# One split of a core's own x for keys, queries and pooling, with the input norm's weights folded into the query and pooling weights

## The chip, the cores and the metric

The kernel runs on the 8 cores of one Trainium2 chip, one program on all of them, with no exchange between the cores. The metric is the device time of the slowest core in microseconds: median of 3 runs 431.29 us (430.66 to 431.53).

## The reference

One encoder block in float32 on 2048 tokens of width 1024, with 16 learned meta tokens prepended:

```
h = rmsnorm(x, norm_mix);  q, k, v, u = split(h @ w_in)     # 512, 128, 128, 512 columns
q, k = rope(rmsnorm(q, q_norm)), rope(rmsnorm(k, k_norm))   # 8 query heads, 2 key heads of 64
attn = rmsnorm(softmax(q k / 8) v, attn_out_norm)
pool = rmsnorm(per-group map(window mean(u) - u), pool_scale)  # windows 2, 4, 8, 16
x = x + concat(attn, pool) @ w_out
x = x + (silu(h2 @ w_gate) * (h2 @ w_up)) @ w_down          # h2 = rmsnorm(x, norm_ffn)
out = rmsnorm(x, norm_final), meta tokens dropped
```

## The kernel before

Each core owns 256 tokens. It computes queries, pooling and the FFN for them alone, and keys and values for all 2064 tokens. Every product of float32 operands is made of three matmuls of rounded parts (`matmul3`): hi x hi, hi x lo and lo x hi. So each operand is split first: ScalarE (ACT) writes the rounded hi (`split_hi`, line 65), and VectorE (DVE) or GpSimd (POOL) subtracts it from the source to give lo. The 1/rms of a token is applied after the projections; the weight of the input norm, `g_in`, is applied per row of the contraction, as a scale in the split.

Each engine's program is an order written out by hand, with semaphores between engines; DMAs are issued in order by the sync engine (SP). The projection stage, the first 100 us, goes like this.

- The core's own x, with the 16 meta tokens and a halo of 8 tokens on each side, is `x_own`, 8 k-tiles of 128 x 288, loaded in four parts of two k-tiles. It is split twice. `split_raw(i)` splits a part unscaled into the rooms of the x ring (`rounded` slots 0 and 1, `x_lo` slots 0 and 1) and the meta tokens into a room in `k_st`; these feed `own_keys_values(k)` on TensorE (PE) against `wkv_hi`, `wkv_lo`, which carry `g_in`. Later `split_own(k)` splits each k-tile again, scaled by `g_in`, into `xo_hi` and `xo_lo`; these feed `queries(k)` and, after the pairs, `pool_input(k)`. The query weights (`split_q(k)`, 8 pieces of 128 x 512) and the pooling weights (`split_u(k)`, 8 pieces) are split unscaled.
- After the own tokens TensorE runs `queries(0..7)` (6 matmuls of 512 columns each) with `own_sums` behind the second, then the seven pairs of 128-token tiles of the other cores, `keys_values(i, j)`, tiles 2 to 15 (24 matmuls of 256 columns for a tile). Pair i's tiles are split by ACT (`split_x(t)`, 128 x 1024); the lo of the even tile is DVE's, that of the odd one POOL's. Tile 2 (`CT`) uses the x ring's slot 0, which the own tokens held, so ACT waits for `kv_done` 3 before it.
- POOL's queue: three folds of `x_squares`, four small `fill` and `query_fill`, the key and query gains (four multiplications on `rope`, which wait for the first rope load and for `ident`), then `split_x(CT + 1)`, `key_add`, and so on.
- The sums of squares of the other tokens are ACT's `square(n)` on rows of `x_tok`, counted in `ss_done`. SP's `load_tokens(n)` waits, from n = 6 on, for `ss_done` n - 2. All later loads of x (`load_x(3)` and on) stand behind it in SP's order.
- The stage ends with `split_u(0)` and `q_high(0, 0)` on ACT (the hi of the first turned queries), for which TensorE's `first_tail` and first chunk of scores wait. Then `pool_input(k)` alternates on TensorE with the first chunks of scores. The pooling weights come through four buffers, `qu_raw`; `load_u(k)` for k of 4 and on waits until the lo of piece k - 4 is written.
- After that come the attention (4 steps), the output projection and the FFN, which the diff does not touch.

## Time and profile before

| | |
|---|---|
| median of 3 runs | 431.29 us |
| the profiled execution | 431.52 us |
| its span on the slowest core (core 6) | 429.7 us |
| spans of cores 0, 1, 2, 3 | 428.8, 428.3, 428.5, 428.5 us |
| spans of cores 4, 5, 7 | 429.1, 429.0, 427.5 us |
| TensorE, DVE, ACT, POOL busy | 96%, 70%, 61%, 42% of the span |
| read from HBM | 61.57 MB |

The span is the time from a core's first to its last instruction; 1.8 us of the execution lie around the longest span. The profile below is that of core 6 unless it says otherwise. An engine's busy share is a mean over stages with different limits, so what an edit is worth is read from its own stage: which wait ended last there.

### The profile page before, as it was taken

The page shows a single profiled execution, that of the slowest core. Times are in us where ns is not written, and L with a number is a line of the kernel's source. Part 1 is how long each engine was busy: PE and PEld are TensorE (multiplying, and loading weights), DVE is VectorE, ACT ScalarE, POOL GpSimd, SP SyncE. Part 2 cuts the span into 40 slices and gives each one's busy share as a digit, 9 for nine tenths or more (in the row PEclk, how much of TensorE's full clock was granted, in tenths as well). Part 3 has the DMA queues.
Part 4 walks back from the last instruction along what each step waited for, and adds up shares of the span by engine and source line. Part 5 has one row for each costly group of instructions (what it writes and reads, how often), then busy time and mean ns, then how long its engine had stood idle before and what let it go on. Part 6 is the DMA issues. An engine that isn't in the chain of part 4 may idle for free.

```text
span 429.7 us, 7564 instructions; the slowest of 8 cores (427.5 to 429.7 us)
## 1 busy us (share of the span) xinstructions
PE 411.0 (96%) x2932; PEld 376.8 (88%) x2932; DVE 301.2 (70%) x432; ACT 260.4 (61%) x449; POOL 180.3 (42%) x158
## 2 busy tenths in 40 slices
PE   8798999899999999989999999999999999999993
PEld 7677999897777777756999999999999999999993
DVE  3699999786858777669999755555655565555542
ACT  3876677866778787799657544444444444444441
POOL 0388896593868596576433221112111211121101
PEclk9999999999999999999999999999999999999996
DMA  7894999459100000002454655556655565551002
GB/s 207 280 322 141 300 320 317 159 131 309 39 0 2 0 1 2 0 2 84 161 153 170 226 189 195 177 177 190 196 177 177 186 194 186 171 185 51 0 2 98
DMA packets 20596, 63.11 MB, mean 147 GB/s; under 512 B 3024, under 2 KB 3920, under 8 KB 19536
## 3 DMA queue, kind: packets, MB, share of 16 engines
q1 hardware_dynamic: 20128, 62.36, 45.1%
q8 instruction: 23, 0.38, 0.4%
q10 hardware_dynamic: 432, 0.27, 0.2%
q14 instruction: 13, 0.11, 0.1%
HBM read 61.57 MB, written 1.05 MB: 146 GB/s over the span
## 4 chain that ended last, share of the span: by engine, by line
PE 65%; DVE 9%; ACT 8%; DMA 7%; issue 6%; POOL 4%; SPq 0%; DVEq 0%; ACTq 0%; POOLq 0%
PE ps L70 16%; PE ps L71 16%; PE ps L72 16%; DMA x_own<-in_x_own 3%; PE ps L807 3%; PE ps L808 3%; PE ps L777 2%; PE ps L823 2%; DMA ws_raw<-in_x_rest 2%; PE ps L824 2%; PE ps L825 2%; DMA x_tok<-in_x_tok 2%; ACT rounded L65 2%; DVE p_lo L358 1%; PE ps L1001 1%
## 5 line engine op out<-in xcount | busy, mean ns | idle before, releaser
L653 POOL TENSOR_TENSOR silu<-silu,rs 128x256 f32<-128x256 f32 x22 | 31.0, 1409 | 149.4 <-ACT silu L1282 149.4
L358 POOL TENSOR_TENSOR p_lo<-probs,p_hi 128x512 fp32r<-128x512 f32 x32 | 43.5, 1362 | 30.7 <-ACT p_hi L65 30.1
L65 ACT ACTIVATE rounded<-ws_raw 128x1024 fp32r<-128x1024 f32 (+1 forms) x35 | 35.9, 1032 | 33.3 <-PE ps L72 30.1
L1102 ACT ACTIVATE probs<-ps 128x512 f32<-128x512 f32 (+1 forms) x68 | 40.9, 601 | 18.1 <-PE ps L808 17.2
L65 ACT ACTIVATE p_hi<-probs 128x512 fp32r<-128x512 f32 (+1 forms) x68 | 42.4, 630 | 0.0
L70 PE MATMUL ps<-wkv_hi,rounded 128*128 128x256 f32 x128 | 37.0, 289 | 4.8 <-DVE wkv_lo L1317 3.2
L358 DVE TENSOR_TENSOR p_lo<-probs,p_hi 128x512 fp32r<-128x512 f32 x32 | 26.2, 821 | 16.5 <-ACT p_hi L65 16.4
L72 PE MATMUL ps<-wkv_hi,x_lo 128*128 128x256 f32 x128 | 35.8, 280 | 0.0
L71 PE MATMUL ps<-wkv_lo,rounded 128*128 128x256 f32 x128 | 35.7, 279 | 0.0
L65 ACT ACTIVATE k_st<-ws_raw 128x1024 fp32r<-128x1024 f32 x19 | 20.1, 1060 | 24.5 <-PE ps L72 24.5
L1497 DVE TENSOR_TENSOR v_hi<-ws_raw,v_hi 128x1024 fp32r<-128x1024 f32 x18 | 25.0, 1388 | 11.8 <-ACT v_hi L65 11.8
L1497 DVE TENSOR_TENSOR k_st<-ws_raw,k_st 128x1024 fp32r<-128x1024 f32 x19 | 23.3, 1225 | 13.6 <-ACT k_st L65 13.5
L65 ACT ACTIVATE v_lo<-ws_raw 128x1024 fp32r<-128x1024 f32 x18 | 19.1, 1061 | 22.4 <-PE ps L72 22.4
L1497 DVE TENSOR_TENSOR rounded<-ws_raw,rounded 128x1024 fp32r<-128x1024 f32 x18 | 23.1, 1286 | 13.0 <-ACT rounded L65 13.0
L65 ACT ACTIVATE v_hi<-ws_raw 128x1024 fp32r<-128x1024 f32 x18 | 19.1, 1060 | 21.5 <-PE ps L72 21.5
L1497 DVE TENSOR_TENSOR w_over_u<-ws_raw,v_lo 128x1024 fp32r<-128x1024 f32 x17 | 21.9, 1289 | 12.2 <-ACT v_lo L65 12.2
L1454 DVE TENSOR_REDUCE mx<-ps 128x1 f32<-128x1024 f32 x24 | 28.9, 1217 | 2.1 <-PE ps L777 2.0
L70 PEld LDWEIGHTS ps<-wkv_hi,rounded 128*128 128x128 f32 x128 | 24.2, 189 | 6.4 <-DVE wkv_lo L1317 4.0
L823 PE MATMUL ps<-p_hi,v_hi 128*128 128x512 f32 x64 | 26.2, 410 | 1.6 <-DVE p_lo L358 0.9
L807 PE MATMUL ps<-q_hi,k_st 128*128 128x512 f32 x64 | 26.1, 408 | 1.3 <-ACT probs L1102 1.3
L808 PE MATMUL ps<-q_lo,k_one 65*128 65x512 f32 x64 | 25.4, 396 | 0.0
L825 PE MATMUL ps<-p_lo,v_hi 128*128 128x512 f32 x64 | 25.3, 395 | 0.0
(307 smaller groups left out, 1532.3 us busy)
## 6 DMA issues: line engine op xcount, KB each, us to landing
ws_raw<-in_w_stream SPq DMA_DIRECT2D x74, 512.0 KB, 3.6
ws_raw<-in_x_rest SPq DMA_DIRECT2D x7, 1024.0 KB, 9.6
x_tok<-in_x_tok SPq DMA_DIRECT2D x12, 512.0 KB, 8.6
qu_raw<-in_w_qu SPq DMA_DIRECT2D x12, 256.0 KB, 8.8
x_own<-in_x_own SPq DMA_DIRECT2D x4, 288.0 KB, 10.6
q_raw<-in_w_kv SPq DMA_DIRECT2D x1, 1024.0 KB, 7.1
ws_raw<-in_w_qu SPq DMA_DIRECT2D x4, 256.0 KB, 14.5
ws_raw<-in_x_tok SPq DMA_DIRECT2D x2, 512.0 KB, 9.5
```

Of the source, the lines that this page charges most:

```text
L65: return act.activation(hi, src, ACT.Copy, scale=scale)
L70: pe.matmul(out, st_hi, mv_hi, start=start, stop=False)
L71: pe.matmul(out, st_hi, mv_lo, start=False, stop=False)
L72: return pe.matmul(out, st_lo, mv_hi, start=False, stop=stop)
L358: subtract(dst[keys_of, n % RING, :], probs[keys_of, n % P_RING, :], p_hi[keys_of, n % RING, :].bitcast(F32), ALU.subtract).then_inc(pool_ ...
L653: pool.tensor_tensor(silu[:, f % 2, :], silu[:, f % 2, :], rs2[:], ALU.mult).then_inc(scaled_done, 1)
L807: pe.matmul(ps[0:r, bank, :], high, q_hi[:, g, :], start=True, stop=False)
L808: pe.matmul(ps[0:r, bank, :], one, q_lo[:, g, :], start=False, stop=True).then_inc(scored, 1)
L823: pe.matmul(ps[:, bank, :], m.v_hi[0:r, g, kt, :], hi, start=kt == 0, stop=False)
L825: pe.matmul(ps[:, bank, :], m.v_hi[0:r, g, kt, :], lo, start=False, stop=False).then_inc(valued, 1)
L1102: act.activation(probs[0:r, n % P_RING, :], ps[0:r, 4 + (g + kt) % 2, :], ACT.Exp, scale=SCALE).then_inc(exp_done, 1)
L1497: dve.tensor_tensor(w_lo[w % HI], m.w_raw[:, w % RAW, :], w_hi[w % HI].bitcast(F32), ALU.subtract).then_inc(w_lo_done, 1)
```

## The change

- `split_raw` goes. `split_own(i)` now takes a whole part of `x_own` (two k-tiles, 128 x 576), unscaled, into `xo_hi` and `xo_lo`, and is used for keys and values, queries and pooling alike.
- The query weights are split with the scale `g_in` (on DVE a `scalar_tensor_tensor` in the place of a `tensor_tensor`). The pooling weights are first scaled in place by a new ACT instruction, `scale_u(k)`, and then split as before.
- The scales of the pooling weights stand in ACT's order one or more places ahead of their splits: 0 ahead of `split_u(0)` and `q_high`, 1 behind it, 2 ahead of the last `head_norm`, 3 ahead of `split_u(2)`, 4 and 5 ahead of `split_u(4)` and the last `key_hi`, 6 and 7 one piece ahead.
- Tile 2's split moves: on ACT ahead of `split_q(6)`, `split_q(7)`, without its wait for `kv_done`; on DVE behind `split_q(5)`. ACT's split of tile 3 stays behind `split_q(7)`. POOL waits for `x_lo_even` 1 before its lo of tile 3.

```diff
@@ gpsimd
             gains(1, CT, CT + 3)
+            pool.wait_ge(x_lo_even, 1)
             split_x(CT + 1)
@@ tensor: queries, pool_input, own_keys_values
-                pe.wait_ge(xo_lo_done, k + 1)
...
-                    pe.wait_ge(xo_lo_done, KT)
...
-                    pe.wait_ge(raw_lo_done, k // PART + 1)
+                    pe.wait_ge(xo_lo_done, k // PART + 1)
...
-                    hi, lo = (meta_hi[:, k, :], meta_lo[:, k, :]) if i else (x_hi[:, j, k, :], x_lo[:, j, k, :])
-                    last = matmul3(pe, kv_room(i, j), hi, lo, halves(wkv_hi[:, k, :]), halves(wkv_lo[:, k, :]),
+                    c0 = columns(tiles(i)[j]).start
+                    c = slice(c0, c0 + tokens_of(i))
+                    last = matmul3(pe, kv_room(i, j), xo_hi[:, k, c], xo_lo[:, k, c], halves(wkv_hi[:, k, :]), halves(wkv_lo[:, k, :]),
@@ scalar
-            def split_own(k):
-                split_hi(act, xo_hi[:, k, :], m.x_own[:, k, :], g_in[:, k:k + 1]).then_inc(xo_hi_done, 1)
...
-            def split_raw(i):
+            def split_own(i):
                 act.wait_ge(own_in[i], 16)
-                split_hi(act, own_room(x_hi, i), part(m.x_own, i)[:, :, 0:OWN].rearrange("p k (s n) -> p s k n", s=CT))
-                split_hi(act, part(meta_hi, i), part(m.x_own, i)[:, :, OWN:OWN + META]).then_inc(raw_hi_done, 1)
+                split_hi(act, part(xo_hi, i), part(m.x_own, i)).then_inc(xo_hi_done, 1)
...
-                split_hi(act, wq_hi[k % WQ_RING], wq_raw[k]).then_inc(wq_hi_done, 1)
+                split_hi(act, wq_hi[k % WQ_RING], wq_raw[k], g_in[:, k:k + 1]).then_inc(wq_hi_done, 1)
+
+            def scale_u(k):
+                act.wait_ge(qu_in[k % QU_RING], 16 * (k // QU_RING + 2))
+                act.activation(qu_raw[:, k % QU_RING, :], qu_raw[:, k % QU_RING, :], ACT.Copy, scale=g_in[:, k:k + 1]).then_inc(u_scaled, 1)
 
             def split_u(k):
-                act.wait_ge(qu_in[k % QU_RING], 16 * (k // QU_RING + 2))
...
+                act.wait_ge(u_scaled, k + 1)
                 split_hi(act, wu_hi[k % U_RING], qu_raw[:, k % QU_RING, :]).then_inc(u_hi_done, 1)
...
-                if t == CT:
-                    act.wait_ge(kv_done, 3)
...
-            split_own(0)
             split_q(0)
             own_squares(OWN_PARTS - 1)
             for k in range(1, WQ_RING + 2):
-                split_own(k)
                 split_q(k)
             own_square_sums()
-            split_own(6)
-            split_own(7)
+            split_x(CT)
             split_q(6)
             split_q(7)
-            split_x(CT)
             split_x(CT + 1)
...
                 if i == PAIRS - 1:
                     split_u(1)
+                    scale_u(2)
                 head_norm(i)
...
                 if i == PAIRS - 2:
+                    scale_u(0)
                     split_u(0)
                     q_high(0, 0)
+                    scale_u(1)
...
+            scale_u(3)
             split_u(2)
             key_hi(PAIRS - 2)
             split_u(3)
+            scale_u(4)
+            scale_u(5)
             split_u(4)
             key_hi(PAIRS - 1)
             for k in range(5, KT):
+                if k + 1 < KT:
+                    scale_u(k + 1)
                 split_u(k)
@@ vector
-                dve.tensor_tensor(wq_lo[k % WQ_RING], wq_raw[k], wq_hi[k % WQ_RING].bitcast(F32), ALU.subtract).then_inc(wq_lo_done, 1)
...
-                dve.scalar_tensor_tensor(xo_lo[:, k, :], m.x_own[:, k, :], g_in[:, k:k + 1], xo_hi[:, k, :].bitcast(F32),
-                                         ALU.mult, ALU.subtract).then_inc(xo_lo_done, 1)
+                dve.scalar_tensor_tensor(wq_lo[k % WQ_RING], wq_raw[k], g_in[:, k:k + 1], wq_hi[k % WQ_RING].bitcast(F32),
+                                         ALU.mult, ALU.subtract).then_inc(wq_lo_done, 1)
...
-            def split_raw(i):
-                dve.wait_ge(raw_hi_done, i + 1)
...
+            def split_own(i):
+                dve.wait_ge(xo_hi_done, i + 1)
+                dve.tensor_tensor(part(xo_lo, i), part(m.x_own, i), part(xo_hi, i).bitcast(F32), ALU.subtract).then_inc(xo_lo_done, 1)
...
-            for k in range(WQ_RING + 2):
-                split_own(k)
+            for k in range(6):
                 split_q(k)
-            split_own(6)
-            split_own(7)
-            split_q(6)
-            split_q(7)
             split_x(CT)
+            for k in range(6, KT):
+                split_q(k)
             key_mults(0)
```

## Rows read from the trace of the kernel before

**Rows 1.** Timeline of TensorE: start us, us, line, operation, shapes, [idle before <-releaser].

```profile
22.00 0.40 PE L72 MATMUL ps<-rounded,xo_lo 128*128 128x512 f32 x1
...
23.39 0.50 PE L70 MATMUL ps<-rounded,xo_hi 128*128 128x512 f32 x1 [0.98 <-DVE rounded L1308]
...
33.71 0.40 PE L72 MATMUL ps<-x_lo,xo_lo 128*128 128x512 f32 x1
35.56 0.39 PE L70 MATMUL ps<-wkv_hi,rounded 128*128 128x256 f32 x1 [1.45 <-DVE x_lo L1329]
```

**Rows 2.** Timeline of DVE, same columns.

```profile
21.42 1.91 DVE L1308 TENSOR_TENSOR rounded<-qu_raw,rounded 128x512 fp32r<-128x512 f32 x1
...
30.25 5.26 DVE L1329 TENSOR_TENSOR x_lo<-ws_raw,rounded 128x1024 fp32r<-128x1024 f32 x1 [0.17 <-ACT rounded L65]
...
46.56 1.22 DVE L1329 TENSOR_TENSOR x_lo<-ws_raw,rounded 128x1024 fp32r<-128x1024 f32 x1
```

**Rows 3.** Timeline of POOL: the first gain, and the lo of tile 3.

```profile
30.09 0.45 POOL L504 TENSOR_TENSOR rope<-rope,g_qk 128x128 f32<-128x128 f32 x1
...
32.04 2.39 POOL L493 TENSOR_TENSOR x_lo<-ws_raw,rounded 128x1024 fp32r<-128x1024 f32 x1
```

**Rows 4.** Timeline of ACT from the last query to the first scores.

```profile
34.21 2.01 ACT L65 ACTIVATE rounded<-ws_raw 128x1024 fp32r<-128x1024 f32 x2 [2.26 <-PE ps L72]
36.99 0.46 ACT L1083 ACTIVATE sdh<-ssh 128x4 f32<-128x4 f32 x2 [0.78 <-DVE ssh L1359]
...
38.32 1.04 ACT L1060 ACTIVATE x_tok<-x_tok 128x1024 f32<-128x1024 f32 x1
...
75.74 1.06 ACT L1060 ACTIVATE x_tok<-x_tok 128x1024 f32<-128x1024 f32 x1 [1.29 <-DMA x_tok<-in_x_tok]
...
80.90 0.58 ACT L65 ACTIVATE q_hi<-ps 128x512 fp32r<-128x512 f32 x1
...
87.21 0.58 ACT L1070 CAST k_st<-ps 64x512 fp32r<-64x512 f32 x1 [1.01 <-PE ps L731]
```

**Rows 5.** Timeline of SP: loads of w_qu 6 and 7, rope, x, x_tok.

```profile
9.94 1.46 SPq L382 DMA_DIRECT2D ws_raw<-in_w_qu  x2
11.45 4.27 SPq L421 DMA_DIRECT2D rope<-in_rope  x2
15.76 2.58 SPq L417 DMA_DIRECT2D ws_raw<-in_x_rest  x1
...
27.01 12.79 SPq L408 DMA_DIRECT2D x_tok<-in_x_tok  x2
```

**Rows 6.** Share of the 16 DMA engines in two stretches: us, PE busy, clock, DMA share, GB/s.

```profile
40.00:42.00 2.00, 2.00 (x19) 1.00 0.17 16
...
48.00:56.00 8.00, 7.90 (x65) 1.00 0.94 305
```

**Rows 7.** Groups of ACT by form, 0 to 93 us: busy us, mean ns | idle before.

```profile
L65 ACT ACTIVATE rounded<-qu_raw 128x512 fp32r<-128x512 f32 x10 | 6.1, 624 | 2.8 <-DMA qu_raw<-in_w_qu 2.8
...
L65 ACT ACTIVATE xo_hi<-x_own,g_in 128x288 fp32r<-128x288 f32 x8 | 4.1, 522 | 0.0
L65 ACT ACTIVATE wkv_hi<-q_raw,g_in 128x256 fp32r<-128x256 f32 x8 | 3.6, 495 | 3.5 <-DMA q_raw<-in_w_kv 3.5
```

**Rows 8.** What TensorE of core 4 waited for, to 120 us: us, times, longest.

```profile
PE ps L70 <- DVE rounded L1308: 0.5, 1, 0.5
```

**Rows 9.** DMA issues, us to landing: w_qu 6 and 7, first rope, second x_rest.

```profile
ws_raw<-in_w_qu SPq DMA_DIRECT2D x2, 256.0 KB, 16.3
...
rope<-in_rope SPq DMA_DIRECT2D x1, 320.0 KB, 16.5
...
ws_raw<-in_x_rest SPq DMA_DIRECT2D x1, 1024.0 KB, 15.6
```

**Rows 10.** Loads of pooling weights, us to landing: whole page, then 81 to 90 us.

```profile
qu_raw<-in_w_qu SPq DMA_DIRECT2D x12, 256.0 KB, 8.8
...
qu_raw<-in_w_qu SPq DMA_DIRECT2D x4, 256.0 KB, 2.7
```

More of the change, by code:

```diff
@@ L155, in layer @@
         x_hi = m.rounded[:].rearrange("p s (k n) -> p s k n", k=KT)
-        meta_hi, meta_lo = (m.k_st[:, 0, h * P:(h + 1) * P].rearrange("p (k n) -> p k n", n=META) for h in range(2))
         x_squares = x_tok[:].rearrange("p t n -> p (t n)")[:, 0:KT * XO]
@@ L222, in layer @@
         xo_hi_done, xo_lo_done = sem("p_xo_hi_done"), sem("p_xo_lo_done")
-        raw_hi_done, raw_lo_done, wkv_hi_done, wkv_lo_done = (sem("p_raw_hi_done"), sem("p_raw_lo_done"), sem("p_wkv_hi_done"),
-                                                              sem("p_wkv_lo_done"))
+        wkv_hi_done, wkv_lo_done = sem("p_wkv_hi_done"), sem("p_wkv_lo_done")
         own_folds = sem("p_own_folds")
         wq_hi_done, wq_lo_done, q_used = sem("p_wq_hi_done"), sem("p_wq_lo_done"), sem("p_q_used")
+        u_scaled = sem("p_u_scaled")
         u_hi_done, u_lo_first, u_lo_done, u_used = sem("p_u_hi_done"), sem("p_u_lo_first"), sem("p_u_lo_done"), sem("p_u_used")
@@ L329, in sums @@
             return x[0:tokens_of(i), i % 2, 0:len(tiles(i)) * KV]
-        def own_room(x, i):
-            return x[:, 0:CT, i * PART:(i + 1) * PART, :]
         def part(x, i):
@@ L1175, in _ @@
             for i in range(OWN_PARTS):
-                split_raw(i)
+                split_own(i)
                 for k in range(i * PART, (i + 1) * PART):
@@ L1307, in split_q @@
                 dve.wait_ge(wq_hi_done, k + 1)
-                dve.tensor_tensor(wq_lo[k % WQ_RING], wq_raw[k], wq_hi[k % WQ_RING].bitcast(F32), ALU.subtract).then_inc(wq_lo_done, 1)
-            def split_own(k):
-                dve.wait_ge(xo_hi_done, k + 1)
-                dve.scalar_tensor_tensor(xo_lo[:, k, :], m.x_own[:, k, :], g_in[:, k:k + 1], xo_hi[:, k, :].bitcast(F32),
-                                         ALU.mult, ALU.subtract).then_inc(xo_lo_done, 1)
+                dve.scalar_tensor_tensor(wq_lo[k % WQ_RING], wq_raw[k], g_in[:, k:k + 1], wq_hi[k % WQ_RING].bitcast(F32),
+                                         ALU.mult, ALU.subtract).then_inc(wq_lo_done, 1)
             def split_kv(k):
@@ L1318, in split_kv @@
                                          ALU.mult, ALU.subtract).then_inc(wkv_lo_done, 1)
-            def split_raw(i):
-                dve.wait_ge(raw_hi_done, i + 1)
-                dve.tensor_tensor(own_room(x_lo, i), part(m.x_own, i)[:, :, 0:OWN].rearrange("p k (s n) -> p s k n", s=CT),
-                                  own_room(x_hi, i).bitcast(F32), ALU.subtract)
-                dve.tensor_tensor(part(meta_lo, i), part(m.x_own, i)[:, :, OWN:OWN + META], part(meta_hi, i).bitcast(F32),
-                                  ALU.subtract).then_inc(raw_lo_done, 1)
+            def split_own(i):
+                dve.wait_ge(xo_hi_done, i + 1)
+                dve.tensor_tensor(part(xo_lo, i), part(m.x_own, i), part(xo_hi, i).bitcast(F32), ALU.subtract).then_inc(xo_lo_done, 1)
             def split_x(t):
@@ L1559, in _ @@
             for i in range(OWN_PARTS):
-                split_raw(i)
+                split_own(i)
                 for k in range(i * PART, (i + 1) * PART):
                     split_kv(k)
-            for k in range(WQ_RING + 2):
-                split_own(k)
+            for k in range(6):
                 split_q(k)
-            split_own(6)
-            split_own(7)
-            split_q(6)
-            split_q(7)
             split_x(CT)
+            for k in range(6, KT):
+                split_q(k)
             key_mults(0)
```

## The prediction

> **What bounds the kernel now.** I read the views in this order: the spans of all cores, the timelines of the engines to 45 us, the waits, the DMA share by stretches, and the chain of waits from 34 to 101 us. From 100 us on TensorE hardly waits and nothing there is edited, so the gain or loss has to be made before.
>
> TensorE's timeline has two holes that the change touches. Steps within the queries are 0.23 us from start to start. Between 22.00 and 23.39 one query piece is late: 1.39 - 0.23 = 1.16 us, and the first step after the hole takes 0.11 longer, together about 1.26 us. Between the last query at 33.71 and tile 2 at 35.56 the hole is 1.85 - 0.23 = 1.6 us [rows 1]. The first comes from a DVE subtract of 1.91 us in the place of 0.68 (the same instruction uncontended), the second from DVE's lo of tile 2, 5.26 us in the place of 1.2 [rows 2]. That one starts 0.16 us after POOL has begun its gains; POOL then runs five instructions end to end, until 32.04 + 2.39 = 34.43, and DVE ends one normal duration later, at 35.5 [rows 2, 3]. It is so on all eight cores.
>
> The third thing to see is that TensorE does not alone set the end of the stage. SP stands at 27.01 for 12.8 us [rows 5], because the second load of that row waits for `square(3)`, which ACT reaches at 38.32 [rows 4]. So the DMA engines are at 0.17 in 40 to 42 us, and at 0.94 from 48 us on [rows 6], and near that until 79. At 75.74 ACT waits for rows of `x_tok`, and is then busy without a break up to `q_high` at 80.90 [rows 4], for which TensorE waits. What is won before 35 us reaches the end only as far as it moves `square(3)` and with it the stream of loads.
>
> **The change part by part.**
>
> *Own x once.* Gone from ACT are eight 128x288 splits of 0.52 us and four small ones [rows 7]; DVE loses as many. At the last waited-for own part one instruction of each engine goes, against 64 more elements at 0.84 ns: 0.1 us earlier for TensorE, my estimate. Before 16 us the stage waits for loads of weights and x, and nothing moves. TensorE has the same matmuls.
>
> *Scale in the query weights.* A scaled 128x256 split takes 0.495 and one of 288 0.522, so 0.84 ns for an element; a scaled 128x512 is 0.495 + 256 x 0.84 ns = 0.71 against 0.62 unscaled [rows 7]. Eight times 0.09 is 0.7 us of ACT, hidden, since ACT waits for TensorE between the query pieces.
>
> *The hole at 22 us.* Between the own part and query piece 1 DVE had two scaled subtracts of xo_lo that are gone; one of them and piece 1 were stretched by POOL's folds. Now piece 1 starts near 19.6, waits for at most one fold of 1.45 us and is there by 21.7, before 22.1. The hole of 1.26 closes. On core 4 the idle time there is 0.5 in the place of 0.98 [rows 8], so 0.8 closes.
>
> *Tile 2 earlier.* Its x is loaded at 22 and ACT splits it at about 24.3 (behind `own_square_sums`), DVE's lo starts near 25.4 and ends near 26.6, beside POOL's tiny fills. It can't meet the gains: the first rope load lands at 11.45 + 16.5 = 27.95 [rows 5, 9]. Query piece 6 follows at 27.4 and piece 7, whose weights land between 26.2 and 27.7 (9.94 + 16.3, or 1.46 later) [rows 5, 9], at 28.3; TensorE wants them at 29.7 and 31.1. The new wait of POOL is over by then; behind it stands POOL's lo of tile 3, done by 32.5, wanted at 35.3. The hole of 1.6 closes. TensorE is at tile 2 by 0.1 + 1.26 + 1.6 = 3.0 us earlier, at 32.6.
>
> *How much of it reaches the end.* `square(3)` stands behind the split of tile 4 (34.21, released by the last query) and behind a wait of 0.78 for key sums that were late because DVE was held [rows 4]. The last query ends 0.1 + 1.26 = 1.36 earlier; tile 4's x is there at 15.76 + 15.6 = 31.4 [rows 5, 9]. With the 0.78 gone `square(3)` is 2.1 us earlier; on core 4 it is 0.1 + 0.8 + 0.78 = 1.7. The DMA engines idle before that point, so the stream restarts as much earlier, and as it is saturated afterwards it lands as much earlier. Small holes in the stream between 44 and 51 us also close, since DVE is early: 0 to 0.8, I take 0.3. DVE's lo of tile 6 at 46.56 [rows 2], with which TensorE was level, moves by about 3 and does not hold it up.
>
> *Scaling the pooling weights.* `scale_u(0)` is new between the last `deviations` and `q_high`, on an ACT that is busy there: 0.71, and 0.03 for the wait of `split_u(0)` on it, 0.74 us on the path. `scale_u(1)` to `(3)` fall into 1.2 us in which ACT waited. `scale_u(5)` makes ACT wait for a reload before `split_u(4)` and the last `key_hi`: issued near 84.1, 2.7 us to landing [rows 10], 0.6 later through the shifted `split_u(1)`, then three instructions of 0.5 to 0.7: the last `key_hi` ends near 89.2 in the place of 87.8 [rows 4]. DVE takes its lo at 88.94 now, so its queue of maxima slips by 0.3, of which TensorE feels 0 to 0.3, I take 0.15. The two last scales delay ACT's copies of keys by 1.6 us against 3.5 us of waiting before the first exp: hidden.
>
> Sum on core 6: 2.1 + 0.3 - 0.74 - 0.15 = 1.5; on core 4: 1.7 + 0.3 - 0.89 = 1.1. Their spans, 429.7 and 429.1, become 428.2 and 428.0, so 1.5 us come off the execution's 431.52: 430.0. The profiled run lies 0.23 above the median of 431.29, so I say 429.9.
>
> **A rule weighed.** DVE's 5.26 us passed over five POOL instructions, not one [rows 2, 3]. The Trainium skill, SBUF — State Buffer, "Who interferes with whom", says that DVE and GpSimd share a port pair that whoever is first holds for one whole instruction. By that rule a DVE subtract loses at most one POOL instruction (0.6 us among the gains), and the first rival below would cost nothing; by the row it can lose the whole run of them. I keep the row, as a rival.
>
> **The rivals.**
>
> *Query piece 7 is held in tile 2's place.* If POOL has its fills done and the rope is there before DVE starts on piece 7 (26.3 to 27.7; the rope's landing leaves a margin of only 0.3 us on core 6), POOL runs four gains (2.07 us) and, with tile 3's hi ready in time, its lo (2.39) end to end. Piece 7 is then ready 5.1 us after the first gain, at 33.0, against 31.1: TensorE waits 1.3 to 1.9. `square(3)` then moves by 0.3 to 0.8, less 0.9 for the scales: no change, 431.4. For it speaks that the same hold stood on all cores; against it that DVE's piece should be first, and that the folds at 19.6 let DVE in after each.
>
> *The stream does not move.* If the DMA engines, and not SP's wait, set when the loads land (for instance since loads issued at 38 queue behind the tail of those before), ACT at 75.74 stays, and only the scales' cost and the closed holes are left: 431.3. Against it: 0.17 share in 40 to 42 [rows 6].
>
> *More reaches the end.* All of TensorE's 3.0 and DVE's lead reach `q_high`: 3.0 - 0.9 = 2.1, 429.2.
>
> *Slower: the reload blocks ACT.* The last `key_hi` now stands behind the wait for pooling piece 5. DVE's queue of maxima and TensorE's first chunks stand behind it. Past 2.7 us every us of the reload costs one; from 4.2 us it eats the 1.5 and the kernel is slower. The median over all 12 loads is 8.8 us [rows 10], made under a full stream; at that it would be 430 + 5 = 435, at 5.5 us 431.3 + 1.3 = 432.6. Against it: the four late loads of before took 2.7 with the stream over.
>
> **How the numbers follow.** Forecast 0.55, its own range 429.1 to 430.8 (core by core terms of 0.6 to 2.3); more reaches the end 0.07; piece 7 held 0.17; the stream stays 0.08; slower by the reload 0.13. A measurement of this kernel tells about 0.2%, 0.86 us, from no change. Faster by that is nine tenths of the forecast and the larger gain, 0.57; slower is the reload's case and a little of piece 7, 0.14; within it 0.29. The range of 8 in 10 goes from 428.9, below the larger gain, to 432.2, above the held piece and the mild end of the reload.
>
> **What would show it.** No gap at 22 us on TensorE; DVE's lo of tile 2 at 1.2 us near 25.4; tile 2 on TensorE at 32.6 right behind the last query; SP released near 37.6; ACT's row at 75.74 at 73.5; `q_high` near 79.2; the last `key_hi` less than 1 us late against it. Wrong would be: a DVE subtract over 4 us on piece 6 or 7, SP's release unmoved, or ACT waiting over 4 us for pooling weights.

## Result and profile after

The kernel after takes 429.27 us (median of 7 runs, 428.26 to 430.08), the kernel before beside it on the same chip 430.93 (7 runs, 430.61 to 431.53). The ratio is 0.9965, 95% interval 0.9952 to 0.9979: 1.5 us or 0.35% faster. On a second chip the ratio was again 0.9965. Every ratio here is against the kernel before on the same chip and compares executions in the chip's undisturbed, fast state alone, while the medians beside it take in all executions, so the quotient of two medians can differ from the ratio by 0.1%.

The profiled execution took 430.08 us; its slowest core is 4, with a span of 428.3 us. Here are core 4's rows, which answer to core 6's of before. TensorE's first query matmul is at 19.03 us on core 4, and was at 20.84 on core 6 and 20.11 on core 4 of before. That start hangs on when the core's own x lands and scatters by 1 to 2 us over cores and executions, so from here on I also count from that matmul.

TensorE's timeline of the kernel after, around the step from the first query piece to the second, around the one to the third with `own_sums` in it, and at the first pair of tiles: start, duration, instruction, in brackets the idle time before it.

```profile
20.20 0.39 PE L72 MATMUL ps<-rounded,xo_lo 128*128 128x512 f32 x1
20.43 0.40 PE L70 MATMUL ps<-rounded,xo_hi 128*128 128x512 f32 x1
...
21.59 0.39 PE L72 MATMUL ps<-rounded,xo_lo 128*128 128x512 f32 x1
21.83 0.65 PE L695 MATMUL ps<-ones,x_tok 128*128 128x1 f32 x6
22.41 0.50 PE L70 MATMUL ps<-x_lo,xo_hi 128*128 128x512 f32 x1
...
30.64 0.39 PE L72 MATMUL ps<-x_lo,xo_lo 128*128 128x512 f32 x1
30.88 0.28 PE L70 MATMUL ps<-wkv_hi,rounded 128*128 128x256 f32 x1
```

Neither hole of [rows 1] is left. The first query piece and the second are 0.23 us apart (20.20 to 20.43), the last query and tile 2 0.24, as inside the queries. DVE and POOL on the same core:

```profile
23.89 1.23 DVE L1320 TENSOR_TENSOR x_lo<-ws_raw,rounded 128x1024 fp32r<-128x1024 f32 x1 [0.30 <-ACT rounded L65]
25.04 0.74 DVE L1306 SCALAR_TENSOR_TENSOR x_lo<-ws_raw,g_in,x_lo 128x512 fp32r<-128x512 f32 x1
26.32 0.97 DVE L1306 SCALAR_TENSOR_TENSOR x_lo<-ws_raw,g_in,x_lo 128x512 fp32r<-128x512 f32 x1 [0.54 <-ACT x_lo L65]
```

```profile
25.85 0.47 POOL L500 TENSOR_TENSOR rope<-rope,g_qk 128x128 f32<-128x128 f32 x1 [0.69 <-DMA rope<-in_rope]
26.28 0.46 POOL L501 TENSOR_TENSOR rope<-rope,g_qk 128x128 f32<-128x128 f32 x1
26.70 1.05 POOL L500 TENSOR_TENSOR rope<-rope,g_qk 128x192 f32<-128x192 f32 x1
27.71 0.59 POOL L501 TENSOR_TENSOR rope<-rope,g_qk 128x192 f32<-128x192 f32 x1
28.27 2.41 POOL L489 TENSOR_TENSOR x_lo<-ws_raw,rounded 128x1024 fp32r<-128x1024 f32 x1
...
33.22 2.50 POOL L489 TENSOR_TENSOR x_lo<-ws_raw,rounded 128x1024 fp32r<-128x1024 f32 x1 [1.43 <-ACT rounded L65]
```

Tile 2's lo takes 1.23 us in the place of 5.26 [rows 2] and is done before POOL's gains begin; POOL starts the lo of tile 3 at 28.27 in the place of 32.04 [rows 3]. ACT and SP:

```profile
31.14 2.01 ACT L65 ACTIVATE rounded<-ws_raw 128x1024 fp32r<-128x1024 f32 x2 [3.11 <-PE ps L72]
33.05 0.28 ACT L1077 ACTIVATE sdh<-ssh 128x4 f32<-128x4 f32 x2
...
34.19 1.04 ACT L1054 ACTIVATE x_tok<-x_tok 128x1024 f32<-128x1024 f32 x1
...
70.41 1.06 ACT L1054 ACTIVATE x_tok<-x_tok 128x1024 f32<-128x1024 f32 x1 [1.33 <-DMA x_tok<-in_x_tok]
...
75.05 0.71 ACT L1032 ACTIVATE qu_raw<-qu_raw,g_in 128x512 f32<-128x512 f32 x1
75.85 0.63 ACT L65 ACTIVATE rounded<-qu_raw 128x512 fp32r<-128x512 f32 x1
76.38 0.58 ACT L65 ACTIVATE q_hi<-ps 128x512 fp32r<-128x512 f32 x1
...
83.85 0.57 ACT L1064 CAST k_st<-ps 64x512 fp32r<-64x512 f32 x1
87.12 0.72 ACT L1032 ACTIVATE qu_raw<-qu_raw,g_in 128x512 f32<-128x512 f32 x1 [2.70 <-DMA qu_raw<-in_w_qu]
```

```profile
24.23 11.45 SPq L404 DMA_DIRECT2D x_tok<-in_x_tok  x2
35.72 0.55 SPq L413 DMA_DIRECT2D ws_raw<-in_x_rest  x1
```

The wait of 0.78 ahead of `square(3)` [rows 4] is gone (33.05 has no bracket), `square(3)` is at 34.19, and SP is released at 35.72 (39.85 on core 6 of before, 38.60 on its core 4). What TensorE then waits for on core 4 is new:

```profile
PE ps L752 <- ACT q_hi L65: 1.1, 1, 1.1
```

The table is the view that decides. It holds medians over the eight cores of each profiled execution, taken from the timelines, in us from the first query matmul: the last query's start, the hole before tile 2 (from start to start, less the usual 0.23), the start of POOL's lo of tile 5, SP's issue of the first, second and fourth of the late loads of x (the first stands behind `square(3)`), `q_high`, and the first scores of the attention (the row `ps<-q_hi,k_st` behind 88 us). The last column is the ratio of times.

| kernel | last query | hole | lo of tile 5 | 1st | 2nd | 4th | q_high | scores | ratio |
|---|---|---|---|---|---|---|---|---|---|
| before | 12.37 | 1.62 | 17.29 | 18.49 | 27.47 | 40.84 | 58.45 | 78.59 | |
| after | 11.61 | 0 | 14.19 | 16.69 | 24.47 | 38.03 | 57.43 | 77.54 | 0.9965 |
| after, second chip | 11.62 | 0 | 14.20 | 16.70 | 24.48 | 37.85 | 56.63 | 76.72 | 0.9965 |
| after, no POOL wait | 11.61 | 0 | 14.20 | 16.69 | 24.54 | 38.09 | 57.08 | 77.17 | |
| before + POOL wait | 12.37 | 0 | 16.20 | 17.44 | 26.36 | 39.75 | 57.84 | 77.81 | 0.9989 |
| same, wait ahead of gains | 12.35 | 0 | 16.73 | 17.44 | 26.90 | 40.27 | 58.30 | 78.34 | 0.9997 |
| tile 2 moved, own x twice | 12.37 | 0 | 16.23 | 17.45 | 26.41 | 39.87 | 58.25 | 78.19 | 0.9989 |
| own x once, tile 2 not moved | 11.62 | 0 | 15.57 | 16.70 | 25.76 | 39.32 | 58.24 | 78.33 | 0.9987 |
| before, norm products later | 12.36 | 1.62 | 17.28 | 18.48 | 26.73 | 41.70 | 58.96 | 79.41 | 1.0020 |
| after, no scaling | 11.62 | 0 | 14.20 | 16.70 | 24.48 | 37.85 | 55.76 | 75.81 | 0.9947 |
| piece 0 scaled in its splits | 11.62 | 0 | 14.48 | 16.70 | 24.82 | 38.86 | 57.02 | 77.19 | 0.9958 |
| same, `q_high` first | 11.62 | 0 | 14.20 | 16.70 | 24.47 | 38.17 | 55.52 | 76.35 | 0.9955 |
| same as two above, gains late | 11.62 | 0 | 14.71 | 16.70 | 24.88 | 38.29 | 56.67 | 76.77 | 0.9952 |
| after, two scales first | 11.62 | 0 | 14.20 | 16.70 | 24.49 | 39.07 | 58.45 | 78.37 | 0.9991 |

Up to the second release the medians of three executions of the same code (the run without the wait counted in) agree within 0.1 us, while single cores lie up to 1.4 us later where a load lands late or a query piece is held; the loads' own landings behind it scatter, and `q_high` with them (57.43, 56.63, 57.08), so single figures of the last columns bear differences of about 1 us only. From the first scores on nothing is edited; the rest takes 329 to 330 us in the median over the cores and 328 to 331 on single ones, so the slowest core's time need not follow one core's milestones.

### The profile page after: what moved, and what is told of

The parts are those of the page before. It is cut to its first block, busy times and chain, and to the rows that moved or that the text cites. A ratio compares the mean times of both kernels' runs of the same rounds, so it can differ in the third digit from the quotient of the medians.

```text
span 428.3 us, 7539 instructions; the slowest of 8 cores (423.7 to 428.3 us)
## 1 busy us (share of the span) xinstructions
PE 413.3 (97%) x2932; PEld 380.4 (89%) x2932; DVE 295.5 (69%) x420; ACT 262.0 (61%) x445; POOL 178.3 (42%) x158
## 3 DMA queue, kind: packets, MB, share of 16 engines
HBM read 61.57 MB, written 1.05 MB: 146 GB/s over the span
## 4 chain that ended last, share of the span: by engine, by line
PE 69%; DVE 8%; ACT 7%; DMA 6%; issue 5%; POOL 4%; SPq 0%; ACTq 0%; POOLq 0%; DVEq 0%
PE ps L70 17%; PE ps L71 17%; PE ps L72 17%; PE ps L803 3%; PE ps L804 3%; PE ps L773 2%; PE ps L819 2%; DMA ws_raw<-in_x_rest 2%; PE ps L820 2%; PE ps L821 2%; DMA x_own<-in_x_own 2%; DMA x_tok<-in_x_tok 2%; ACT rounded L65 1%; PE ps L997 1%; PE ps L744 1%
## 5 line engine op out<-in xcount | busy, mean ns | idle before, releaser
L65 ACT ACTIVATE rounded<-ws_raw 128x1024 fp32r<-128x1024 f32 x33 | 34.8, 1056 | 32.3 <-PE ps L72 29.7
L65 ACT ACTIVATE k_st<-ws_raw 128x1024 fp32r<-128x1024 f32 x19 | 20.1, 1059 | 24.2 <-PE ps L72 24.2
L70 PE MATMUL ps<-wkv_hi,rounded 128*128 128x256 f32 x112 | 32.1, 286 | 0.0
L71 PE MATMUL ps<-wkv_lo,rounded 128*128 128x256 f32 x112 | 31.4, 280 | 0.0
L72 PE MATMUL ps<-wkv_hi,x_lo 128*128 128x256 f32 x112 | 31.3, 279 | 0.0
L820 PE MATMUL ps<-p_hi,v_lo 128*64 128x512 f32 x64 | 25.3, 395 | 0.0
```

The lines of the kernel that those rows point to most:

```text
L65: return act.activation(hi, src, ACT.Copy, scale=scale)
L70: pe.matmul(out, st_hi, mv_hi, start=start, stop=False)
L71: pe.matmul(out, st_hi, mv_lo, start=False, stop=False)
L72: return pe.matmul(out, st_lo, mv_hi, start=False, stop=stop)
L820: pe.matmul(ps[0:HD, bank, :], m.v_lo[0:r, g, kt, :], hi, start=False, stop=False)
```

## The experiments

### The POOL wait, own x once, the move: each alone

Two of the edits each aimed at one hole, and the third guards the second. I ran them apart.

The wait alone:

```diff
             gains(1, CT, CT + 3)
+            pool.wait_ge(x_lo_even, 1)
             split_x(CT + 1)
```

> The kernel before with one line more: POOL waits for DVE's lo of tile 2 ahead of its lo of tile 3. Nothing else is changed. Theory (POOL's instructions end to end hold DVE's subtract): DVE's lo of tile 2 still loses the gains but no longer POOL's lo of tile 3, so it takes about 3.0 us in the place of 5.3, TensorE's hole ahead of tile 2 closes from 1.6 us to nearly nothing, square(3) moves by 1 to 1.5 us (the 0.78 of key sums and a little), and the kernel is 0.8 to 1.5 us faster. Rival (DVE's subtract is long for another reason, such as its operands being written late): it stays at 5.3 us, POOL's lo of tile 3 comes 2 us later, and the kernel is the same or up to 1 us slower.

Measured: 430.93 against 431.62 us, 0.9989 (0.9976 to 1.0003). The hole before tile 2 closes on every core. Tile 2's lo still takes 2.9 us on five cores: it no longer meets POOL's split, but meets the gains. The gain in time that I expected, 0.8 to 1.5 us, is not there: 0.5 us, with 0 in the interval.

Own x once alone is the kernel after with tile 2's splits back behind the last query piece, and without the wait:

```diff
             own_square_sums()
-            split_x(CT)
             split_q(6)
             split_q(7)
+            split_x(CT)
             split_x(CT + 1)
...
-            for k in range(6):
+            for k in range(KT):
                 split_q(k)
             split_x(CT)
-            for k in range(6, KT):
-                split_q(k)
```

> The changed kernel with tile 2's splits put back behind query pieces 6 and 7, without POOL's new wait: one split of own x and the norm's weights in the query and pooling weights alone. Theory: the hole at 22 us (1.3 us on the worst core, 0.8 on the others) closes; DVE's lo of tile 2 starts near 28 and falls into POOL's gains and its lo of tile 3, so it takes 4 to 5 us and ends at 31 to 33, and the hole ahead of tile 2 is 0 to 1 us. With 0.9 us paid for the scales the kernel is 0.3 to 1.2 us faster than before. Rival (the move is all of the gain): the hole ahead of tile 2 is 1.6 us as before and the kernel is 0 to 0.9 us slower than before.

Measured: 430.86, 0.9987 (0.9972 to 1.0001). The queries are 0.75 us shorter, and nothing else does that. The hole before tile 2 closes here too: without the second splits of own x DVE comes to tile 2 up to 0.7 us before the gains or between two of them, and takes 1.23 us (1.35 on core 4). I had expected 4 to 5 us.

The move alone is the kernel before with tile 2's splits ahead of `split_own(6)` and with POOL's wait:

> The kernel before with only tile 2's split moved (on ACT ahead of the last two own and query splits, on DVE behind query piece 5) and POOL's wait. Own x is still split twice and no pooling weight is scaled. Theory: DVE has two own subtracts more to do by 31 us and piece 6 is wanted at 31, so the move fits; the hole ahead of tile 2 closes, the hole at 22 us stays, no scale is paid: 1.5 to 2.5 us faster than before, as much as the whole change or more. Rival (the own x had to go first to make room): query pieces 6 or 7 are late, TensorE waits 1 to 2 us among the queries, and the kernel is within 0.8 us of before.

Measured: 430.71, 0.9989 (0.9975 to 1.0002); the hole closes, the queries keep their 12.37 (12.80 on core 0). Of the 1.5 to 2.5 us that I expected 0.5 came.

So each of three edits closes the hole of 1.6 us by itself, and each gives only 0.1%, at most at the edge of what this can tell. Together they give 0.35%. TensorE's holes do not explain that: own x once alone has no hole left, shows the same first release as the kernel after (16.70), and yet lacks 0.22% (its interval and that of the kernel after just overlap, 0.9972 to 1.0001 and 0.9952 to 0.9979). It pays for the scales too, so they are not the difference. What differs is the second release, 25.76 against 24.47.

The wait taken away, in the kernel after:

> The changed kernel without POOL's new wait for DVE's lo of tile 2. Theory (DVE is done with tile 2 near 25 us, before the gains begin): no difference, DVE's lo of tile 2 at 1.2 us on all cores. Rival (the wait keeps POOL from going first): on at least one core DVE's lo of tile 2 or of query piece 7 takes over 3 us.

Measured: 429.98 us in its one profiled execution, and the same milestones as the kernel after in the table, with tile 2's lo at 1.23 us on all eight cores. With tile 2 early the wait has nothing to do.

And the kernel after once more, on a second chip, for the scatter:

> The changed kernel once more on the chip of these runs. If the fall of the granted clock on one core behind the wait for q_high is a matter of chance and not of the program, it shows on none or on another core, and the slowest core is set by the clock late in the kernel: the kernel is 1.2 to 2.2 us faster than before, with slowest-core spans of 426.5 to 428.5.

Measured: 429.53 against 430.77, 0.9965 (0.9949 to 0.9981). TensorE's granted clock stays at 1.00 behind `q_high` on all eight cores; the fall is taken up at the end.

### What held DVE

> The kernel before, with one wait added on GpSimd ahead of the gains (not behind them as in the run with the wait alone): GpSimd starts its gains only when the first half of tile 2's low part is done. It asks what held VectorE. Theory: a VectorE instruction issued just behind the first of several GpSimd instructions in a row stands until they have all passed; it was 5.26 us with gains and a split of GpSimd behind it, 2.92 us with the gains alone. With nothing of GpSimd under it tile 2's low part takes 1.2 us on every core, the hole before tile 2 stays closed, and the time is within 0.2% of the run with the wait alone (0.9989 of before), unless the later gains make tile 3 late. Rival: VectorE is slowed by something else at that place, by TensorE's or ScalarE's traffic or by waiting for the tile itself; then it still takes 2.9 us on most cores.

Against the kernel with the wait alone this is:

```diff
+            pool.wait_ge(x_lo_even, 1)
             gains(0, 0, CT)
             gains(1, CT, CT + 3)
-            pool.wait_ge(x_lo_even, 1)
             split_x(CT + 1)
```

Measured: 431.13 against 431.58, 0.9997 (0.9983 to 1.0011). Core 3 with the wait behind the gains, DVE and then POOL:

```profile
28.71 2.92 DVE L1330 TENSOR_TENSOR x_lo<-ws_raw,rounded 128x1024 fp32r<-128x1024 f32 x1 [0.18 <-ACT rounded L65]
```

```profile
28.55 0.46 POOL L504 TENSOR_TENSOR rope<-rope,g_qk 128x128 f32<-128x128 f32 x1
...
29.95 0.58 POOL L505 TENSOR_TENSOR rope<-rope,g_qk 128x192 f32<-128x192 f32 x1
31.71 2.41 POOL L493 TENSOR_TENSOR x_lo<-ws_raw,rounded 128x1024 fp32r<-128x1024 f32 x1 [1.17 <-DVE x_lo L1330]
```

The same core with the wait ahead of them:

```profile
28.58 1.23 DVE L1330 TENSOR_TENSOR x_lo<-ws_raw,rounded 128x1024 fp32r<-128x1024 f32 x1 [0.25 <-ACT rounded L65]
```

It is 1.22 or 1.23 us on all eight cores. DVE's lo ends one normal duration behind POOL's last instruction (29.95 + 0.58 + 1.2 = 31.7, measured 31.63), as in the kernel before with its five POOL instructions. With none of them under it, it takes its own time. So POOL's run of instructions is what held it: shown by taking it away.

This pair also bears on the larger question. The two kernels differ in POOL's order alone, have the same first release (17.44), and POOL starts tile 5's lo 0.53 us later (16.20, 16.73). The second release comes 0.54 later (26.36, 26.90), `q_high` 0.46, the scores 0.53.

Single cores show the same without an edit. On core 6 of the run without the wait the rope landed late (POOL idle for 1.86 us before its gains), the first release is where it always is (16.70), POOL's lo of tile 5 is 0.70 us late (14.89), and the second release 0.6 (25.08).

### Who sets the second release

In the first eight rows of the table the second release stands 10.2 to 10.3 us behind the start of POOL's lo of tile 5. POOL runs end to end there: the lo, two gains, two key scalings, three products for the norms, a fill that DVE's key sum needs; behind that sum ACT's `head_norm` and `square(5)`, for which SP waits. To test it I took POOL's three products out of the way, in the kernel before:

```diff
-            pool.wait_ge(rs_done, 2)
-            for n, t in enumerate((0, 1, NT)):
-                ...
             fill(2)
             for i in range(FIRST, PAIRS):
...
                 key_add(i)
+                if i == FIRST:
+                    pool.wait_ge(rs_done, 2)
+                    for n, t in enumerate((0, 1, NT)):
+                        ...
```

> The kernel before with one edit: GpSimd's three small products for the rows' norms (1.53 us on core 6, at 43.92) stand behind its key sums of the pair of tiles 4 and 5 instead of ahead of them. It asks who sets the second release of the stream of loads. In the runs so far the second late load of x is issued 10.2 us after GpSimd starts the low part of tile 5, at 27.47 us from the first query matmul in the kernel before and 24.47 in the kernel after. Theory: GpSimd's line, end to end from tile 3 on, sets it. VectorE waits 0.63 us for GpSimd's fill at that place, so with 1.53 us taken out of GpSimd's way VectorE's wait goes, and the second release comes 0.6 us earlier, near 26.8, with the first release where it was, 18.49, and the fourth near 40.3 in the place of 40.84. More than 0.6 us can't come, since VectorE's own line is next. The time goes down by 0.2 to 0.6 us, 0.9985 to 0.9995, about as much as this can tell from nothing. Rival: the DMA engines or the start of tile 5 set the second release and GpSimd merely runs along; then it stays at 27.4 to 27.5.

Measured: 431.46 against 430.67, 1.0020 (1.001 to 1.003). Core 1 of the kernel before, DVE's key sum and POOL's lo of tile 7:

```profile
43.43 0.42 DVE L1359 TENSOR_REDUCE ssh<-k_sq 128x4 f32<-128x260 f32 x1 [0.64 <-issue]
```

```profile
45.12 2.64 POOL L493 TENSOR_TENSOR x_lo<-ws_raw,rounded 128x1024 fp32r<-128x1024 f32 x1 [1.09 <-ACT rounded L65]
```

The same core, with the products later:

```profile
42.96 0.41 DVE L1360 TENSOR_REDUCE ssh<-k_sq 128x4 f32<-128x260 f32 x1
```

```profile
43.86 3.15 POOL L601 TENSOR_SCALAR rs_diag<-ident,rs 128x128 f32<-128x128 f32 x3
46.98 2.38 POOL L493 TENSOR_TENSOR x_lo<-ws_raw,rounded 128x1024 fp32r<-128x1024 f32 x1
```

DVE's wait of 0.64 goes and the second release comes 0.74 us earlier (26.73), the first unmoved: as the POOL theory said, and against the rival. The time I expected to fall rose. The three products, beside a busy DVE, take 3.15 us in the place of 1.53 and stand ahead of tile 7's lo, so the third release is 0.9 later (33.96 against 33.07), the fourth 0.86, the scores 0.8, and the time 0.8 to 0.9. POOL's line sets the later releases too, and what it loses there reaches the end nearly one for one.

### What the scaling costs

No scaling at all (the input norm's weight is left out of the pooling branch, all `scale_u` gone):

> The changed kernel without any scaling of the pooling weights: the norm's weight is left out of the pooling branch, so eight ACT instructions of 0.71 us are gone. Theory (0.74 us on the path ahead of q_high, the rest hidden): from tile 2's first matmul to q_high 0.7 us less than in the changed kernel (44.9 in the place of 45.6, median over the cores), from q_high to the first scores the same 20.1 us, and no core waits over 0.5 us for q_high. Rival (the seven other scales cost too, through the reloads): from q_high to the first scores 0.3 us or more less than in the changed kernel.

Measured: 428.51 against 430.77, 0.9947 (0.9928 to 0.9967), 0.2% or 0.8 us less than the kernel after. Up to the fourth release it is that kernel; `q_high` is 0.9 to 1.7 us earlier than in its three executions, which scatter by 0.8 themselves, and TensorE does not wait for it on any core. From `q_high` to the scores it takes 20.15 us against 20.1: the seven later scales cost nothing.

Piece 0 scaled inside its two splits, as the query pieces are, instead of by an instruction of its own:

```diff
+                if k == 0:
+                    act.wait_ge(qu_in[0], 32)
+                    split_hi(act, wu_hi[0], qu_raw[:, 0, :], g_in[:, 0:1]).then_inc(u_hi_done, 1)
+                    return
...
-                    scale_u(0)
                     split_u(0)
                     q_high(0, 0)
...
-                dve.tensor_tensor(wu_lo[k % U_RING], qu_raw[:, k % QU_RING, :], wu_hi[k % U_RING].bitcast(F32),
-                                  ALU.subtract).then_inc(u_lo_first, 1)
+                dve.scalar_tensor_tensor(wu_lo[k % U_RING], qu_raw[:, k % QU_RING, :], g_in[:, k:k + 1], wu_hi[k % U_RING].bitcast(F32),
+                                         ALU.mult, ALU.subtract).then_inc(u_lo_first, 1)
```

> The changed kernel with pooling piece 0 scaled inside its two splits (ACT with the scale, DVE as a scalar_tensor_tensor), so that no scaling instruction stands ahead of q_high. Pieces 1 to 7 are as in the changed kernel. Theory (what stands ahead of q_high is on the path): the wait of TensorE for q_high falls by 0.65 us, on the core where it was 1.1 and where the granted clock fell behind it the clock stays at 1.00, and the kernel is 0.6 to 1.5 us faster than the changed one, 2.3 to 3.1 faster than before. Rival (q_high is hidden on most cores, where TensorE waits only 0.2 to 0.5 us, and the slowest core is set elsewhere): within 0.4 us of the changed kernel, 1.3 to 2.1 faster than before.

Measured: 429.96 against 431.62, 0.9958 (0.9945 to 0.9972); TensorE's wait for `q_high` is gone on all eight cores. The time is 1.8 us below before and 0.3 below the kernel after, well inside the intervals: what the rival said, not the 0.6 to 1.5 us of the theory. The fourth release is 0.8 us late in this execution (38.86), so the milestone `q_high` does not show the gain. Then `q_high` ahead of `split_u(0)` as well:

> As the kernel with pooling piece 0 scaled in its splits, and q_high ahead of piece 0's split on ACT. Theory (ACT's queue up to q_high is the path): q_high 0.6 us earlier, and TensorE then waits 0.3 to 0.6 us more for piece 0's lo behind first_tail, so the first scores are 0 to 0.3 us earlier than with piece 0 scaled in its splits. Rival (TensorE reaches first_tail later than q_high anyway, as its wait for q_high is already 0 on all cores there): the first scores are 0 to 0.5 us later, since the pooling piece is late.

Measured: 428.75 against 430.77, 0.9955 (0.994 to 0.9969). `q_high` is 1.5 us earlier than with piece 0 scaled in its splits, the scores 0.8. But the fourth release, which the edit cannot move, is itself 0.7 earlier. Counted from it `q_high` gains 0.8 us and the scores 0.15, since TensorE now waits for the pooling piece instead, 0.2 to 0.8 us on four cores. The ratio is the same within the noise. And the opposite, one scale more ahead of `q_high`:

```diff
                     scale_u(0)
+                    scale_u(1)
                     split_u(0)
                     q_high(0, 0)
-                    scale_u(1)
```

> The kernel after, with the scaling of pooling piece 1 moved from behind q_high to ahead of it: two scalings, 1.45 us, stand ahead of q_high instead of one. Theory (ScalarE's line sets when TensorE gets the first query's high part): TensorE's wait for it grows from about 0.5 to about 1.2 us in the median over the cores, and every core has one; the time is 0.5 to 0.9 us above that of the kernel after, about 429.9 to 430.3 us where that gave 429.3, more if the granted clock dips behind the wait on more cores than one. Rival (the wait is hidden, the end is set elsewhere, for instance by the transfer of the queries' or keys' rows): the wait stays near 0.5 us or does not move the start of the scores, and the time is that of the kernel after within 0.3 us.

Measured: 431.21 against 431.58, 0.9991 (0.9979 to 1.0003), 1.1 us above the ratio of the kernel after. The wait for `q_high` is 0.8 us in the median, 0.6 to 1.6, and on every core, where the kernel after had 0 to 1.2. The direction holds; the size does not follow from the wait alone, because the fourth release was 1 us late in this execution (39.07), before any scale runs. How much of the 1.1 us is that scatter stays open.

### The held query piece

The rival that a query piece would be held in tile 2's place is found on no core of the kernel after in its first execution and on one, core 7, on the second chip. The same hold stands on core 7 with piece 0 scaled in its splits and on core 7 with `q_high` first (pieces 6 and 7 of 2.64 and 2.88 us each time). Core 7 on the second chip, DVE (two pieces in one row), then POOL, then TensorE:

```profile
26.03 5.44 DVE L1306 SCALAR_TENSOR_TENSOR x_lo<-ws_raw,g_in,x_lo 128x512 fp32r<-128x512 f32 x2
```

```profile
24.92 1.24 POOL L508 TENSOR_SCALAR k_sq<-ss 16x2 f32<-16x2 f32 x1
26.13 0.45 POOL L500 TENSOR_TENSOR rope<-rope,g_qk 128x128 f32<-128x128 f32 x1
...
28.37 2.54 POOL L489 TENSOR_TENSOR x_lo<-ws_raw,rounded 128x1024 fp32r<-128x1024 f32 x1 [0.26 <-ACT rounded L65]
```

```profile
31.52 0.50 PE L70 MATMUL ps<-x_lo,xo_hi 128*128 128x512 f32 x1 [0.89 <-DVE x_lo L1306]
```

On this core the rope was there before POOL had done its small fill, so POOL went on into its gains without a pause. Piece 6 stood for the four gains (2.64 us), and piece 7, at 28.59, for the lo of tile 3 (2.88 us). The queries take 12.77 us there against 11.62, so TensorE lost 1.15 us where the rival had 1.3 to 1.9, and this core was the slowest of the eight (428.2 us, the next 427.4). To prevent it, POOL's gains go behind the last query piece, on top of the scaled piece 0:

```diff
+            pool.wait_ge(wq_lo_done, KT)
             gains(0, 0, CT)
             gains(1, CT, CT + 3)
```

> The kernel after, with two edits: pooling piece 0 scaled inside its two splits (as in the run with that alone, 0.9958 of before), and GpSimd's gains held until the low parts of all query pieces are done. It asks whether the gains are what makes VectorE late for the last query pieces on single cores (core 7 of an earlier run: two pieces in 5.44 us, its queries 12.76 us against 11.62 us). Theory: no VectorE split of a query piece exceeds 1.1 us on any core, all eight cores have queries of 11.6 us, and the time is 0.9945 to 0.996 of before; the gains come about 1.5 us later and tile 3's low part, GpSimd's next, must not be late for that: it was 28.27 us in the kernel after and is needed near 32. Rival 1: GpSimd's split of tile 3 comes too late and opens a hole of 0.5 to 1 us behind tile 2; the time is that of the kernel after or above. Rival 2: a late rope or piece, not the gains, made those cores late; then a core at 12.7 us remains.

Measured: 429.37 against 431.58, 0.9952 (0.9937 to 0.9968). The queries take 11.6 us on all eight cores. POOL's lo of tile 5 is 0.5 us later than in the kernel after, and the second release 0.4. This is the best ratio measured of a kernel that does all the work; its interval overlaps those of its neighbours, so it is not shown to be faster than they are.

## Why the prediction was right, and where its terms were off

The forecast was 429.9 us and 1.5 us of gain on core 6; measured were 429.27 and 1.5 us by the ratio. The direction and the total held, but the total held by luck in part: two errors offset each other, and it was the sum of one core. In the profiled executions core 6 went from 429.7 to 425.3 us, 4.4 and not 1.5 (1.05 of it from its earlier start), and core 4, the slowest after, from 429.1 to 428.3, 0.8 where the sum had 1.1.

- **The hole at 22 us.** As said. The queries are 0.76 us shorter on seven cores (0.8 forecast) and 1.26 on core 6 (1.26). The run with own x once alone ties it to that edit.
- **Tile 2.** As said: lo in 1.23 us, no hole on any core, TensorE at tile 2 2.9 us earlier on core 6 and 2.4 on core 4, counted from the first query matmul (3.0 and 2.5 forecast). On the clock of the profile it was 31.6 on core 6, where I had said 32.6, since the stage also began 1.05 us earlier; that is no part of the change (the second chip began at 19.80, before at 19.74). Not foreseen was that each of three edits does it alone.
- **The first release.** Forecast 1.7 us for all cores but 6, measured 1.80 in the median.
- **The step that was mis-sized: "0 to 0.8, I take 0.3" for the stream behind it.** I let the stream follow `square(3)` and added small holes. It follows POOL. The second release is 3.0 us earlier and the fourth 2.8, so the term was 1.0 to 1.2 in the place of 0.3. I had read the row that shows it, POOL's lo of tile 3 ending at 34.43 [rows 3], only for what it does to DVE; POOL waited 1.83 us for the held DVE and then ran end to end to the second release. On core 1 of before:

```profile
33.98 2.41 POOL L517 TENSOR_TENSOR o_sb<-o_sb,k_other 128x256 f32<-128x256 f32 x2 [1.83 <-DVE k_other L1341]
36.36 2.40 POOL L493 TENSOR_TENSOR x_lo<-ws_raw,rounded 128x1024 fp32r<-128x1024 f32 x1
```

  After the change POOL is done early enough to wait for ACT's tile 5 (33.22, bracket 1.43), and so for the last query. The rival "more reaches the end" had this size at the releases, but expected no further loss.
- **The scales: 0.74 us ahead of `q_high`.** About as said, and not more exactly than the scatter allows. Of 2.8 us at the fourth release, 1.0, 1.8 and 1.4 are left at `q_high` in the three executions; without scales 2.7. From the fourth release to `q_high` it is 18.8 to 19.4 us in them, 18.2 and 18.4 in the two kernels with piece 0 scaled in its splits, and 17.9 without scales, so a scale of its own costs 0.4 to 1.5 us there. By the ratios it is 0.8 us of the time, with intervals that overlap. So about 1.4 us were lost between the fourth release and `q_high` where the sum had 0.74; what makes up the rest is not shown. TensorE's wait, which I had not named, is 0.5 in the median.
- **The reload: 0.15 us, and 13% for its rival.** TensorE felt nothing of it: ACT waited 0.16 us for piece 5, and `q_high` to scores is 20.11 us against 20.10. The last `key_hi`, at 83.85, stands 7.6 us behind `q_high` in the median, 1.1 more than before, where the sign that I gave was less than 1. The long wait, 2.70 us at 87.12, is for piece 6, behind the last `key_hi`.
- **Rival "the stream does not move"**: out. The first release moved by 1.8 us and the loads with it, and the gap in the stream is gone: in [rows 6] the DMA share was 0.17, and on core 4 of the kernel after no stretch of 2 us from 26 to 42 us is below 0.67. Two of them:

```profile
36.00:38.00 2.00, 2.00 (x19) 1.00 0.76 236
38.00:40.00 2.00, 2.00 (x19) 1.00 1.06 354
```

- **Rival "query piece 7 is held".** Its condition was that the rope is there before DVE starts on piece 7, and the margin against it was put at 0.3 us. In the kernel after the gains had begun before piece 7 on six of eight cores, and no piece was held: piece 7 took 0.75 to 1.02 us. So the forecast was not saved by the margin that it counted on.
- **The rule weighed.** Both it and the row happen. On core 4 of the kernel after DVE's last query piece ran beside the gains in 0.97 us, and one gain beside it took 1.05 in the place of 0.59: neither waited for more than one instruction of the other, as the Trainium skill, SBUF — State Buffer, "Who interferes with whom", has it. In the kernel before, with the POOL wait alone and for piece 6 on core 7 of the second chip DVE stood for five or four POOL instructions (5.26, 2.92, 2.64 us), and there the rule does not describe the trace. How soon DVE starts behind the first gain does not part the two. In 20 held cases (eight cores before, seven with the norm products later, five with the POOL wait alone) it is 0.13 to 0.16 us. But four other held pieces start 0.10 us before the first gain, and four query pieces that start 0.13 to 0.15 behind it took only 0.86 to 0.88 us. What parts them in every trace is what POOL did just before its first gain. In all 24 held cases POOL comes to the gains without a pause, from a small fill that was itself stretched beside DVE, as on core 6 of before, ahead of the gain at 30.09 [rows 3]:

```profile
28.46 1.66 POOL L512 TENSOR_SCALAR k_sq<-ss 16x2 f32<-16x2 f32 x1
```

With own x once alone that fill takes 0.18 us. In the 65 cases where POOL had been idle before its first gain (0.69 us, waiting for the rope, on core 4 of the kernel after) and DVE had work beside the gains, no DVE instruction lost more than 0.42 us. That is a pattern of the rows, over all eight cores of fourteen executions; no run sets it, so what decides is not shown.

## What to carry to other kernels

When a stall is removed, follow each engine's queue behind it and not only the one that waits: here a lo of 5.26 us on DVE cost more through POOL's next fifteen microseconds than through TensorE's hole, and closing the hole alone gave 0.1%, not clear of nothing. If several edits each close the same hole, ask which queue only all of them shorten, and read it at a later milestone, counted from an event that the change does not touch. An instruction put into a full queue ahead of a value that TensorE awaits is on the path: one of 0.71 us was worth 0.3 to 1.1 us of the time in three pairs of kernels, with intervals that overlap or touch. Folded into the neighbouring instruction's scale operand it took 0.09 us of ACT instead of 0.71.

## What the hardware showed that I had not expected

- TensorE's granted clock fell behind the wait for `q_high` on core 4 of the kernel after:

```profile
76.00:80.00 4.00, 2.98 (x15) 0.75 0.26 68
80.00:82.00 2.00, 2.00 (x10) 0.65 0.38 111
82.00:85.00 3.00, 3.00 (x24) 1.00 0.36 91
```

A mean of 0.75 and 0.65 is a mixture of the two levels, 2.4 and 1.2 GHz; the 288-column matmuls took 0.44 us in the place of 0.29, and `q_high` to scores 20.65 us against 20.1 on the others. The engine had waited 1.07 us just before. In the run without POOL's wait core 4 waited 1.6 us and fell to 0.60 in 80 to 82, and `q_high` to scores took 21.0 us. But core 2 of the kernel after waited 1.2 us at 1.00, and core 6 with two scales first waited 1.6 us at 1.00:

```profile
PE ps L752 <- ACT q_hi L65: 1.6, 1, 1.6
```

```profile
76.00:80.00 4.00, 2.44 (x21) 1.00 0.24 93
80.00:82.00 2.00, 1.71 (x11) 1.00 0.39 135
```

So such a wait can be followed by another 0.5 to 0.9 us of loss, on some cores; what decides is open.

- A small POOL operation that is harmless alone doubles beside DVE: three products of 1.53 us took 3.15, which turned an earlier second release into a slower kernel.
